# Six RMSNorm statistics of a two-layer encoder from split sums, and the final one of layer 0 taken between the next layer's first units

**Trace summary.** One profiled execution on the slowest core, in us unless ns is written; L12 is line 12 of the kernel. 1 busy time (PEld: TensorE's weight loads), 2 busy tenths in 40 slices (PEclk: granted clock), 3 DMA queues, 4 the chain that ended last, 5 costly groups with the idle time before them and its releaser, 6 DMA issues.

```text
span 1900.3 us, 29706 instructions
## 1 busy us (share of the span) xinstructions
PE 1882.2 (99%) x11550; PEld 1677.2 (88%) x11550; DVE 1137.4 (60%) x1857; ACT 906.3 (48%) x1449; POOL 1207.8 (64%) x814
## 2 busy tenths in 40 slices
PE   9999999999999999999999999999999999999997
PEld 7989989888888989989889898998788889899896
DVE  7727657448745745727676476663586377366273
ACT  7525445456425534524565254444564265255252
POOL 6867767555435867857468586765544277678582
PEclk9999999999999999999999999999999999999999
DMA  4433423232223232323224223223222133323231
GB/s 157 137 100 124 133 84 112 78 100 67 67 67 111 89 112 89 105 97 105 84 101 158 74 104 113 88 89 111 78 68 77 45 111 112 111 90 134 68 109 69
DMA packets 54999, 186.46 MB, mean 98 GB/s; under 512 B 6440, under 2 KB 7976, under 8 KB 54860
## 3 DMA queue, kind: packets, MB, share of 16 engines
q1 hardware_dynamic: 53136, 181.61, 28.9%
q10 hardware_dynamic: 1724, 2.96, 0.4%
HBM read 182.44 MB, written 3.15 MB: 98 GB/s over the span
## 4 chain that ended last, share of the span: by engine, by line
PE 88%; POOL 6%; DVE 2%; ACT 2%; issue 1%; DMA 0%; SPq 0%; DVEq 0%; ACTq 0%; POOLq 0%
PE bank L691 17%; PE bank L693 17%; PE bank L692 17%; PE pair L691 9%; PE pair L693 9%; PE pair L692 9%; POOL w_lo L594 1%; PE pair L986 1%; POOL w_lo_x L613 1%; POOL w_lo L613 1%; PE pair L1014 1%; PE bank L971 1%; PE bank L1026 1%; PE bank L729 1%; PE bank L738 1%
## 5 line engine op out<-in xcount | busy, mean ns | idle before, releaser
L585 POOL TENSOR_TENSOR w_lo<-raw,w_hi 128x512 fp32r<-128x512 f32 (+1 forms) x240 | 315.6, 1340 | 384.9 <-ACT w_hi L1093 384.8
L691 PE MATMUL bank<-hg_hi,w_hi 128*128 128x256 f32 (+1 forms) x1396 | 447.0, 320 | 0.7 <-DVE bank L1575 0.7
L692 PE MATMUL bank<-hg_lo,w_hi 128*128 128x256 f32 (+1 forms) x1396 | 441.3, 316 | 0.0
L693 PE MATMUL bank<-hg_hi,w_lo 128*128 128x256 f32 (+1 forms) x1396 | 441.2, 316 | 0.0
L691 PEld LDWEIGHTS bank<-hg_hi,w_hi 128*128 128x128 f32 x1396 | 264.8, 190 | 22.0 <-issue 5.0
L692 PEld LDWEIGHTS bank<-hg_lo,w_hi 128*128 128x128 f32 x1396 | 265.0, 190 | 18.2 <-issue 1.2
L693 PEld LDWEIGHTS bank<-hg_hi,w_lo 128*128 128x128 f32 x1396 | 265.0, 190 | 17.6
L1093 ACT ACTIVATE w_hi<-raw 128x1024 fp32r<-128x1024 f32 (+1 forms) x120 | 124.2, 1035 | 264.3 <-PE bank L693 126.9
L1542 DVE SCALAR_TENSOR_TENSOR h<-pair,h 128x512 f32<-128x512 f32 x100 | 68.9, 690 | 259.4 <-PE pair L693 259.2
L691 PE MATMUL pair<-a_hi,w_hi 128*128 128x512 f32 x440 | 172.7, 393 | 1.9 <-issue 1.1
L693 PE MATMUL pair<-a_hi,w_lo 128*128 128x512 f32 x440 | 171.7, 390 | 0.0
(11 more groups left out here) (291 smaller groups left out, 4895.5 us busy)
## 6 DMA issues: line engine op xcount, KB each, us to landing
raw<-in_w_gu SPq DMA_DIRECT2D x96, 512.0 KB, 3.7
raw_x<-in_w_gu SPq DMA_DIRECT2D x80, 512.0 KB, 3.9
raw<-in_w_p SPq DMA_DIRECT2D x56, 512.0 KB, 3.5
raw_x<-in_w_dn SPq DMA_DIRECT2D x32, 512.0 KB, 3.8
raw<-in_w_dn SPq DMA_DIRECT2D x32, 512.0 KB, 3.6
raw<-in_w_o SPq DMA_DIRECT2D x16, 512.0 KB, 3.4
raw_x<-in_w_dn SPq DMA_DIRECT2D x16, 384.0 KB, 3.4
raw<-in_w_dn SPq DMA_DIRECT2D x16, 384.0 KB, 3.4
```

What stands on the lines that cost most here:

```text
L585: ins = pool.tensor_tensor(columns(lo_[:, part, :]), source[:, part.start * P:part.stop * P], columns(hi[:, part, :]).bitcast(F32), ALU.su ...
L691: pe.matmul(out, hi[:, 0, :], m_hi, start=first, stop=False)
L692: pe.matmul(out, hi[:, 0, :], m_lo, start=False, stop=False)
L693: return pe.matmul(out, lo_[:, 0, :], m_hi, start=False, stop=last)
```

**Old kernel.**

| | before |
|---|---|
| median of 3 runs | 1902.07 us (1901.91 to 1903.26) |
| the profiled execution's own time | 1902.16 us |
| its span, first to last instruction | 1900.3 us |
| mean granted TensorE clock | 0.998 |
| busy: PE, DVE, ACT, POOL | 1882.2, 1137.4, 906.3, 1207.8 us |
| DMA, mean over the span | 98 GB/s |

**Reference program.**

```python
for l in range(DEPTH):
    h = x + 0.5 * _swiglu(_rmsnorm(x, ffn1_norm[l]), ffn1_wg[l], ffn1_wu[l], ffn1_wd[l])
    u = _rmsnorm(h, mix_norm[l])
    ...                                # p = u @ w_in[l], retention and differential attention
    h = h + jnp.concatenate([ret, dif], axis=-1) @ w_out[l]
    h = h + 0.5 * _swiglu(_rmsnorm(h, ffn2_norm[l]), ffn2_wg[l], ffn2_wu[l], ffn2_wd[l])
    x = _rmsnorm(h, final_norm[l])

def _rmsnorm(x, g):
    y = xf * lax.rsqrt(jnp.mean(xf * xf, axis=-1, keepdims=True) + EPS)
    return y * g
```

**Modification.**

- Two buffers `norm_hi` and `norm_lo` hold a sum of squares, rounded to float32r, and its rest. ACT rounds (`norm_high`), DVE subtracts (`norm_low`), and PE takes the statistic in two float32r matmuls with `ones_r` (`norm_matmuls`).
- That is done for six sums: mix of both layers, ffn2 of both layers, the final norm of layer 0 and the first norm of layer 1. The very first norm of the program and the final norm of layer 1 stay as they were.
- For these norms the last addition goes to PSUM bank 7 (`norm_total`), and not to `acc`. The final norm of layer 0 has no eighth square in `up` any more: it is added like the others.
- The final statistic of layer 0 leaves the end of the layer: PE takes it in `first_two` of layer 1, where the next norm's statistic was. The next norm's follows after `first_two`, ahead of the unit s = 2.
- ACT's `factor` for the final norm of layer 0 (its Ln and Exp) stands in `opening_tiles` of layer 1, after `mix_high` of r = 2, and not at the end of layer 0. `opening_mean` on DVE also waits for its Exp.
- A memory reservation of the program is made smaller (last line of the diff), which makes place for the two buffers; no DMA uses it.

```diff
@@
+        norm_hi = sb("norm_hi", [P, 2, T], F32R)
+        norm_lo = sb("norm_lo", [P, 2, T], F32R)
...
+        norm_total = norm_sq[(KD - 1) % 2]
...
@@ tensor
+            def norm_matmuls(l, n, buffer):
+
+                pe.wait_ge(norm_lo_done, at(norm_lo_done, l, n + 1))
+                pe.matmul(stat, ones_r[:, :], norm_hi[:, buffer, :], start=True, stop=False)
+                return pe.matmul(stat, ones_r[:, :], norm_lo[:, buffer, :], start=False, stop=True)
+
+            def norm_split_statistic(l, which, n):
+                pe.wait_ge(consts_r, at(consts_r, 0, 1))
+                if stat_index(which):
+                    pe.wait_ge(stat_free, at(stat_free, l, stat_index(which)))
+                norm_matmuls(l, n, 0).then_inc(stat_done, 1)
...
                 def norm_statistic():
-                    if f == 0:
+                    if l + f == 0:
                         pe.wait_ge(acc_next_done, at(acc_next_done, l, KD))
-                        if l:
-                            pe.wait_ge(stat_free, at(stat_free, l - 1, STATS))
                         pe.matmul(stat, ones[:, :], acc_next[:, :], start=True, stop=True).then_inc(next_stat_done, 1)
...
+                    elif f == 0:
+                        norm_split_statistic(l - 1, "final", 2)
                     else:
-                        pe.wait_ge(acc_done, at(acc_done, l, 2 * KD))
-                        statistic(l, ones, acc[:, :], stat_index("ffn2"))
+                        norm_split_statistic(l, "ffn2", 1)
...
                     first_two(l, gate_up[0], E_FFN[f], 2 * f, gu_done, norm_statistic)
+                    if f == 0:
+                        pe.wait_ge(stat_free, at(stat_free, l - 1, STATS))
+                        norm_matmuls(l - 1, 3, 1).then_inc(next_stat_done, 1)
...
-                        pe.wait_ge(acc_done, at(acc_done, l, KD))
-                        statistic(l, ones, acc[:, :], stat_index("mix"))
+                        norm_split_statistic(l, "mix", 0)
@@ scalar
+            def norm_high(l, n):
+
+                if n < 3:
+                    act.wait_ge(acc_done, at(acc_done, l, (n + 1) * KD))
+                else:
+                    act.wait_ge(acc_next_done, at(acc_next_done, l + 1, KD))
+                source = norm_total if n < 3 else acc_next[:, :]
+                act.activation(norm_hi[:, n // 3, :], source, ACT.Copy).then_inc(norm_hi_done, 1)
...
             def opening_tiles(l, f):
 
                 first = l + f == 0
+                if l and f == 0:
+                    norm_high(l - 1, 2)
+                    norm_high(l - 1, 3)
                 mix_terms(l, f, 0)
+                if f:
+                    norm_high(l, 1)
...
                 else:
+                    if f == 0:
+                        factor(l - 1, stat_index("final"), rms[:, :], 1.0, rms_ready)
                     opening_factor(l, f)
...
             def attention(l):
+                norm_high(l, 0)
                 factor(l, stat_index("mix"), rms[:, :], 1.0, rms_ready)
...
                 ffn(l, 1)
-                if l < DEPTH - 1:
-                    factor(l, stat_index("final"), rms[:, :], 1.0, rms_ready)
@@ vector
+            def norm_low(l, n):
+
+                dve.wait_ge(norm_hi_done, at(norm_hi_done, l, n + 1))
+                source, i = (norm_total, 0) if n < 3 else (acc_next[:, :], 1)
+                dve.tensor_tensor(norm_lo[:, i, :], source, norm_hi[:, i, :].bitcast(F32), ALU.subtract)\
+                    .then_inc(norm_lo_done, 1)
...
             def opening_tiles(l, f):
 
                 first = l + f == 0
+                if l and f == 0:
+                    norm_low(l - 1, 2)
+                    norm_low(l - 1, 3)
                 mix_sums(l, f, 0)
+                if f:
+                    norm_low(l, 1)
...
             def opening_mean(l):
+                dve.wait_ge(rms_ready, at(rms_ready, l - 1, 4))
                 dve.wait_ge(next_stat_done, at(next_stat_done, l, 1))
...
-    nc = bacc.Bacc("TRN2", target_bir_lowering=False, num_devices=1)
+    nc = bacc.Bacc("TRN2", target_bir_lowering=False, num_devices=1, dynamic_dma_scratch_size=1024)
```

More of the change, by code:

```diff
@@ L327, in build @@
         sq_done = signal("sq_done", 3 * KD)
-        acc_done = signal("acc_done", 3 * KD - 1)
+        acc_done = signal("acc_done", 3 * KD)
         sq_next_done = signal("sq_next_done", KD)
         acc_next_done = signal("acc_next_done", KD)
+        norm_hi_done = signal("norm_hi_done", 4)
+        norm_lo_done = signal("norm_lo_done", 4)
         next_stat_done = signal("next_stat_done", 1)
@@ L816, in norm_statistic @@
                 def norm_statistic():
-                    if f == 0:
+                    if l + f == 0:
                         pe.wait_ge(acc_next_done, at(acc_next_done, l, KD))
-                        if l:
-                            pe.wait_ge(stat_free, at(stat_free, l - 1, STATS))
                         pe.matmul(stat, ones[:, :], acc_next[:, :], start=True, stop=True).then_inc(next_stat_done, 1)
-                        if l == 0:
-                            bias_lines()
-                    else:
-                        pe.wait_ge(acc_done, at(acc_done, l, 2 * KD))
-                        statistic(l, ones, acc[:, :], stat_index("ffn2"))
+                        bias_lines()
+                    elif f == 0:
+                        norm_split_statistic(l - 1, "final", 2)
+                    else:
+                        norm_split_statistic(l, "ffn2", 1)
                 late = l + f == 0
@@ L1068, in _ @@
                 ffn(l, 1)
[L1070 to L1074, removed]
+            pe.wait_ge(acc_done, at(acc_done, l, 3 * KD - 1))
+            pe.wait_ge(stat_free, at(stat_free, l, stat_index("final")))
+            pe.matmul(stat, ones[:, :], acc[:, :], start=True, stop=False)
+            pe.wait_ge(sq_done, at(sq_done, l, 3 * KD))
+            pe.matmul(stat, ones[:, :], up[:, :], start=False, stop=True).then_inc(stat_done, 1)
         @block.scalar
@@ L1221, in square @@
                     act.wait_ge(acc_done, at(acc_done, l, norm * KD + k - 1))
-                out = up[:, :] if norm == 2 and k == KD - 1 else norm_sq[k % 2]
+                out = up[:, :] if (l, norm, k) == (DEPTH - 1, 2, KD - 1) else norm_sq[k % 2]
                 act.activation(out, h[:, k, :], ACT.Square).then_inc(sq_done, 1)
@@ L1526, in add_square @@
                     dve.wait_ge(acc_done, at(acc_done, l, norm * KD + k))
-                    dve.tensor_tensor(acc[:, :], norm_sq[k % 2], acc[:, :], ALU.add).then_inc(acc_done, 1)
+                    total = norm_total if k == KD - 1 else acc[:, :]
+                    dve.tensor_tensor(total, norm_sq[k % 2], acc[:, :], ALU.add).then_inc(acc_done, 1)
+            def norm_low(l, n):
[3 more added lines that the diff above has]
+                    .then_inc(norm_lo_done, 1)
             def add_next_square(l, start, k, squares):
@@ L1752, in ffn @@
                         else:
-                            if k < KD - 1:
+                            if l < DEPTH - 1 or k < KD - 1:
                                 add_square(l, 2, k)
@@ L1843, in attention @@
             def attention(l):
+                norm_low(l, 0)
                 dve.wait_ge(rms_ready, at(rms_ready, l, 2))
@@ L1959, in _ @@
                 ffn(l, 1)
-                dve.wait_ge(rms_ready, at(rms_ready, l, 4))
                 assert steps[0] == DVE_STEPS, steps[0]
+            dve.wait_ge(rms_ready, at(rms_ready, DEPTH - 1, 4))
             for k in range(KD):
```

**Estimate beforehand.** PE was taken as the bound, busy 1882.2 of 1900.3 us. Turn +4.96, four statistics -1.68, clock +2.5 and -0.6 gave +5.2 us, so 1907.2 us, range 1904.2 to 1909.2.

**Outcome.** Run time stayed within half a per cent, up by 0.22%.

| | before | after |
|---|---|---|
| median of 11 runs | 1902.28 us | 1906.13 us (1905.52 to 1908.19) |
| ratio, 95% interval | | 1.0022 [1.0014, 1.003] |
| span of the profiled execution | 1900.3 us | 1905.5 us |

The change makes the kernel slower, by 3.85 us between the medians; the forecast was 1907.2 us, slower. A second comparison gave 1905.86 against 1902.10 us, ratio 1.0019 [1.001, 1.0027].

A forecast was written before the change was run, and what follows sets the result against it.

The forecast's parts named there:

- The gap: Turn of the layers: PE idles 7.6 us for ACT's Ln of the final factor, starting s = 2 4.96 us later.
- The clock: At the turn, the granted clock falls to 0.5 from about 964 for some microseconds: +2.5 us.
- Four statistics: Mix and ffn2 in both layers: two float32r matmuls replace one float32, saving 0.42 us of PE's queue each, -1.68 us.
- Given back: A term of -0.6 us in the forecast's sum; its derivation is not in the text given.
- Rival 3: At the turn, the Ln is ready before PE needs the bank: s = 2 2.60 us earlier, 1897.8 us; chance 0.06.

The follow-up runs named there:

- after, again: The changed kernel unaltered, measured a second time in another comparison: 1905.86 us against 1902.10 us for the kernel before.
- four splits: Against the kernel before: only the mix and ffn2 statistics of both layers split, final and next norm's statistics left float32 in place; 1900.09 us against 1902.02.
- Ln behind 1st: The changed kernel with ACT's Ln and Exp of the final factor moved behind the first mixture: 1900.27 us, against 1902.02 for the kernel before.
- mixtures ahead: The changed kernel with layer 0's last weight unit rounded behind the first mixture's terms and the final factor's Ln and Exp behind the second's: 1897.87 us against 1902.31 before.
- The filler: Unread 512-column matmuls ahead of PE's wait for the Ln: 28 in the changed kernel, 1904.33 us; 14 in "Ln behind 2nd mixture", 1901.18 us.
- the move alone: The changed kernel with its moved order kept but all statistics single float32 matmuls, without roundings or subtractions: 1907.60 us against 1902.02 for the kernel before.
- Ln behind 2nd mixture: The changed kernel with ACT's Ln and Exp of the final factor moved behind the second mixture: 1903.69 us against 1902.10 for the kernel before.

**Why the prediction was right, step by step.**

The sum can be checked part by part, since some waits of PE stand at the same matmul in every kernel. The table gives what each part of a profile took more (+) or less (-) than in the kernel before, in us. The parts end at the matmul behind the wait near 34.5, at layer 0's last product, at the unit s = 2, at the first p6, at the matmul behind the wait near 1047, at the second matmul of the last statistic (1889.46 in the earlier trace rows) and at the end of the span.

| part | after | after, again | four splits | Ln behind 1st | mixtures ahead |
|---|---|---|---|---|---|
| start of the program | +0.9 | -0.1 | +0.7 | -0.2 | -0.3 |
| rest of layer 0 | -0.5 | -0.6 | -0.7 | -0.4 | -0.9 |
| turn, to s = 2 | +5.3 | +5.4 | 0.0 | -2.2 | -2.4 |
| s = 2 to p6 | +1.3 | +1.0 | 0.0 | +2.0 | 0.0 |
| fast tiles behind it | -0.8 | -0.8 | 0.0 | +0.3 | +0.3 |
| rest of layer 1 | -0.8 | -0.9 | -0.9 | -0.8 | -0.8 |
| behind the last statistic | -0.3 | -0.3 | -0.3 | -0.3 | -0.3 |

- **The gap** was the step on which the sign rested, and it came as worked out: wait at the second L808 for the Ln, s = 2 at 19.7 us from the last product (19.34 expected, with the clock full; 0.57 of the 19.68 is the half rate of the two statistic matmuls, so 19.1 compares with it), that is +4.7 us against +4.96. ACT's order and the times of the earlier trace rows were enough for it.
- **The clock** fell as expected; the term was too large. In the first profile it cost nine matmul steps at 0.33 to 0.59 us and not 0.23, 1.8 us; in the second half rate lasted 3.1 us, some 1.5 us. The filler gives 1.5 to 1.8 between medians. I had 2.5, from one row of the program's start, where the granted clock has no record before 6.06 us and the column reads 1.00, so that its half rate was inferred and not read. That the clock would fall at all rested on one case too: the 0.82 of the earlier trace rows, between 1.00 and 0.50, puts the fall at the program's end at 1893.64, 3.06 us after PE's last matmul (1890.58); at the end of all thirteen profiles the fall comes 1.4 to 4.5 us after the last matmul, so in a gap of 7.1 us the conclusion was safe, though one row didn't show it.
- **Four statistics**, -1.68 expected. None of them waits, and where nothing else moves each layer gives 0.8 to 0.9 us, as worked out. The kernel with the four alone has -1.93 by medians. A further part of that, 0.3 us behind the last statistic, was in no sum: in every kernel with the splits the Ln of the last norm starts 1.25 us after the start of the second matmul of its statistic; in the kernel before and with the move alone it is 1.52. The change does not touch that norm, and why it gains stays open. In the changed kernel's two profiles the gain at layer 0's mix norm is partly lost again at 393 us (0.4 and 0.25 us), where a statistic of the attention comes behind GpSimd's rest; in the first profile PE waits 0.2 us for it, and the weight's DMA ahead of it had landed some 0.5 us later than before. Whether the change causes that was not tried; other kernels with the same split show it in part or not at all.
- **Given back**, -0.6 expected; the waits near 1016 and 1026 us have gone, and the fast tiles behind p6 take 0.8 us less.
- Summed by what was measured: 4.7 + 1.8 - 1.7 - 0.8 = +4.0, with 0.3 for the end and about as much for 393 us against it, which cancel; the medians say +3.85. With 2.5 in place of 1.8 for the clock the forecast came out at +5.2, so the clock's term makes half of the error and the gap and the fast tiles 0.2 each.
- **Rival 3 was priced wrongly.** The prediction gave 1897.8 us to a kernel without the gap, with -2.60 us for the statistic that leaves the layer's end. The kernel without the gap has 1900.27: the step that failed was that nothing stands behind the gap. s = 2 starts 2.2 us earlier there, and 2.0 of them are lost again before p6. The slack of p6 at this turn, 0.37 us, was readable in the trace of before, and I had read it only for the opening of ffn2 (2.0 us).
- That nothing of the unit s = 2 fills the gap was an assumption of the forecast, and the changed kernel's trace bears it out: the unit's first weight load starts at 968.86 and its first matmul at 969.29, both behind the statistic that PE began at 968.27. With the statistic put behind it the same unit started without a wait, 11.4 us after the last product and not 19.7, so it was not short of operands. For the clock the same place shows both cases: in the gap of 7.1 us it fell from 1.00 to 0.50, and with 28 useless matmuls in the gap it stayed at 1.00.

**What to carry to other kernels.**

Where a statistic and its release pass through another engine, the engine's order between them counts as much as the matmul: put the release behind no more work than the matmul engine still has before it needs the buffer (here the Ln started 7.7 us after its statistic was ready, and PE had 1.4 us of work left). And before pricing a saving on the bound engine, measure the slack of the next consumer behind it, here 0.37 us at p6: beyond it the saving is only kept if the helper chain starts earlier too. A gap on TensorE of 4 us or more cost more than its length here, and the shortest of these was the dearest in clock (2.3 to 2.7 us for the gap of 4.05 us, 1.5 to 1.8 for the one of 7.1).

**What the runs showed of the hardware that I had not expected.**

- A gap of 4.05 us cost 2.3 to 2.7 us in clock, and one of 7.1 us 1.5 to 1.8. Four profiles have a fall in the middle of the program:

| kernel | gap, us | fell after the last matmul | at 0.50 from, to | half rate after PE's return |
|---|---|---|---|---|
| Ln behind 2nd mixture | 4.05 | 2.4 | 962.02, 968.85 | 5.1 |
| moved alone | 5.62 | 2.4 | 963.65, 970.47 | 3.6 |
| after | 7.10 | 4.1 | 965.24, 972.06 | 3.8 |
| after, again | 7.17 | 3.5 | 963.47, 970.30 | 3.1 |

- In all four the stretch at 0.50 of the full clock was 6.8 us long from fall to rise. So what counted was how much of it lay in the gap: 1.7 us of it in the gap of 4.05 us, 3.0 and 3.7 in those of 7.1. One profile of each kernel does not show how far this varies between executions; the medians with and without filler are of 11 runs each. PE's waits of 0.9 to 1.6 us at the turn brought no fall.
- Replacing idle time by matmuls without a use made two kernels faster, by 1.5 to 1.8 and by 2.5 to 2.7 us.
